# Rotary halves of four heads in one tile, in a hybrid attention and retention layer

**Trace summary.** One profiled execution on the slowest core, in us unless ns is written; L12 is line 12 of the kernel. 1 busy time (PEld: TensorE's weight loads), 2 busy tenths in 40 slices (PEclk: granted clock), 3 DMA queues, 4 the chain that ended last, 5 costly groups with the idle time before them and its releaser, 6 DMA issues.

```text
span 2073.0 us, 44753 instructions; the slowest of 8 cores (2056.2 to 2073.0 us)
## 1 busy us (share of the span) xinstructions
PE 1816.6 (88%) x13530; PEld 981.4 (47%) x13776; DVE 1121.9 (54%) x2649; ACT 1035.3 (50%) x2113; POOL 442.3 (21%) x421
## 2 busy tenths in 40 slices
PE   3657778988899999999969898999989998999799
PEld 2334335544554455545535445444555455555344
DVE  4558736575747355563556557474566626342322
ACT  3356435536754657647534355445565465555211
POOL 2120142213021321123012220123212230221122
PEclk9878999999999999999989999999999999999999
DMA  9986797959241444324434353524443244223442
GB/s 159 131 205 123 171 208 178 203 141 264 95 172 65 162 174 154 123 89 160 152 132 143 121 177 107 191 81 165 175 153 124 101 140 167 83 102 103 163 144 100
DMA packets 91041, 300.65 MB, mean 145 GB/s; under 512 B 10528, under 2 KB 50496, under 8 KB 66112
## 3 DMA queue, kind: packets, MB, share of 16 engines
q1 hardware_dynamic: 46224, 261.87, 35.8%
q0 software_dynamic: 44592, 35.93, 13.4%
HBM read 290.13 MB, written 43.57 MB: 161 GB/s over the span
## 4 chain that ended last, share of the span: by engine, by line
PE 67%; DVE 13%; issue 9%; DMA 5%; ACT 3%; POOL 1%; DVEq 1%; SPq 0%; ACTq 0%; POOLq 0%; another core or an unknown queue 0%
PE pb L1127 19%; PE pb L1143 19%; PE pb L991 6%; PE pb L866 6%; PE pb L1110 5%; PE pb L921 4%; PE pb L1031 4%; DMA sb_xr<-x 2%; DMA sb_WS<-w_down 2%; PE pb L848 1%; DVE sb_rw L1414 1%; DVE sb_rw L1422 1%; ACT sb_PT L1300 1%; PE pb L999 1%; DMA wcache<-sb_WS 1%
## 5 line engine op out<-in xcount | busy, mean ns | idle before, releaser
L1300 ACT ACTIVATE sb_PT<-pb 128x512 bf16<-128x512 f32 (+2 forms) x832 | 437.8, 576 | 232.6 <-PE pb L1031 154.1
L1143 PE MATMUL pb<-sb_WS,sb_actT 128*128 128x512 bf16 x1982 | 465.6, 381 | 24.4 <-DVE sb_rw L1414 6.4
L1127 PE MATMUL pb<-sb_T8h,sb_WS 128*128 128x512 bf16 x1990 | 465.6, 381 | 13.7 <-DVE sb_T8h L1400 5.8
L1780 POOL TENSOR_TENSOR sb_actT<-sb_relu_t 128x512 bf16<-128x512 f32 x256 | 276.1, 1081 | 666.1 <-ACT sb_relu_t L1334 665.3
L1677 DVE TENSOR_TENSOR sb_xh<-sb_xh,pb 128x512 f32<-128x512 f32 x256 | 174.7, 685 | 344.8 <-PE pb L1143 344.2
L1143 PEld LDWEIGHTS pb<-sb_WS,sb_actT 128*128 128x128 bf16 x2048 | 193.4, 98 | 236.6 <-issue 29.1
L1127 PEld LDWEIGHTS pb<-sb_T8h,sb_WS 128*128 128x128 bf16 x2048 | 195.1, 98 | 232.1 <-issue 19.4
L1334 ACT ACTIVATE sb_relu_t<-pb 128x512 f32<-128x512 f32 x256 | 152.2, 598 | 287.7 <-PE pb L1127 269.8
L991 PE MATMUL pb<-sb_QT,sb_ksT 128*128 128x512 bf16 (+3 forms) x595 | 189.2, 350 | 8.7 <-ACT sb_QT L1309 4.4
L866 PE MATMUL pb<-sb_T8x,sb_WS 128*128 128x512 bf16 x686 | 172.5, 394 | 26.8 <-DMA sb_WS<-wcache 6.9
L1031 PE MATMUL pb<-sb_vs_aug,sb_PT 128*128 128x65 bf16 x2176 | 160.1, 194 | 17.4 <-ACT sb_PT L1300 12.4
(11 more groups left out here) (180 smaller groups left out, 2510.8 us busy)
## 6 DMA issues: line engine op xcount, KB each, us to landing
sb_WS<-wcache SPq DMA_DIRECT2D x168, 1024.0 KB, 5.7
sb_xr<-x SPq DMA_DIRECT2D x64, 512.0 KB, 4.2
wcache<-sb_WS SPq DMA_DIRECT2D x25, 1024.0 KB, 10.2
out<-sb_xh SPq DMA_DIRECT2D x32, 512.0 KB, 3.1
sb_WS<-w_in POOLq DMA_DIRECT2D x10, 1024.0 KB, 16.5
sb_WS<-w_up POOLq DMA_DIRECT2D x8, 1024.0 KB, 17.0
sb_WS<-w_down POOLq DMA_DIRECT2D x8, 1024.0 KB, 14.8
sb_WS<-wcache SPq DMA_DIRECT2D x6, 560.0 KB, 4.5
```

Source lines behind the costliest of these rows:

```text
L1127: mm = pe.matmul(bank[b], w[:, kc, fs * 128:(fs + 1) * 128], T8["h"][:, kc, :], start=kc == 0, stop=kc == 7, skip_group_check=True)
L1143: mm = pe.matmul(bank[b], actT[:, i, t * 128:(t + 1) * 128], w[:, i, :], start=i == 0, stop=i == 7, skip_group_check=True)
L1300: act.activation(PT[slot][:, lo:hi], bank[b][:, lo:hi], AF.Exp, scale=0.125).then_inc(*up("act_exp"))
L1780: pool.tensor_tensor(actT[:, i, :], relu_t[fs % 2], relu_t[fs % 2], ALU.mult).then_inc(*up("pool_up"))
```

**Old kernel.**

| what | us |
|---|---|
| time, median of 3 (range) | 2075.28 (2072.95 to 2079.45) |
| span of the profiled execution, slowest core (all cores) | 2073.0 (2056.2 to 2073.0) |
| TensorE (PE) busy, matmuls | 1816.6 (88%) |
| VectorE (DVE) busy | 1121.9 (54%) |
| ScalarE (ACT) busy | 1035.3 (50%) |
| GpSimd (POOL) busy | 442.3 (21%) |
| share of the chain that ended last | PE 67%, DVE 13%, issue 9%, DMA 5%, ACT 3% |

**Task.**

```python
xn = rms_norm(h, ln1_w)                      # 2048 x 1024 per sequence
q, kc, vc, ks, vs, kw, vw, gates, rq, rk, rv, rg = split(xn @ w_in)
q  = rope(rms_norm(q, q_norm_w), pos)        # 8 heads of 64
k* = rope(rms_norm(k*, k_norm_w), pos)       # kc, ks, kw: 2 heads of 64 each
rq = rope(rq, pos); rk = rope(rk, pos) / 8   # retention: 4 heads of 64
o_nsa = g0 * compressed + g1 * selected(top 8 blocks) + g2 * window(256)
o_ret = silu(rg) * group_norm(retention(rq, rk, rv))
h = h + concat(o_nsa, o_ret) @ w_out
h = h + square(relu(rms_norm(h, ln2_w) @ w_up)) @ w_down

def rope(x, pos):                            # half = 32
    x1, x2 = x[..., :half], x[..., half:]
    return concat([x1 * cos - x2 * sin, x2 * cos + x1 * sin])
```

**Patch.** Columns of `w_in` are reordered on the host so that a tile of q, rq or rk holds the first (A) or the second (B) 32 features of four heads, and one pair of tiles holds the halves of ks and kw. The rotation of a pair is eight VectorE operations (six for rk) into a staging tile `turned`; eight DMAs of 32 partitions, issued by ACT, take its 32-row parts to `QT`, `ksT`/`kwT`, `rqx` or `rkT`. The norm of a pair is two accumulated matmuls and one Ln and Exp. The kc tile keeps its rotation matmul. `mneg` and `selbias` take less SBUF; `selbias` is loaded by POOL.

```diff
-          ("rn", m, 5), ("rot", m, 5), ("wuse", ("R", m)), ("proj", m, 7), ("rn", m, 6), ("rot", m, 6),
-          ("proj", m, 8), ("rot", m, 7), ("proj", m, 9), ("rot", m, 8), ("proj", m, 10), ("wfree", ("R", m)),
-          ("rot", m, 9), ("rot", m, 10)]
+          ("rn", m, "q1"), ("mv", m, "q0"), ("wuse", ("R", m)), ("proj", m, 7), ("rot", m, "q1"),
+          ("proj", m, 8), ("proj", m, 9), ("mv", m, "q1"), ("rot", m, "rq"), ("proj", m, 10), ("wfree", ("R", m)),
+          ("mv", m, "rq"), ("rot", m, "rk"), ("mv", m, "rk")]
...
+        elif kind == "mv":                                  # planner's clocks
+            self.put(self.get("turned", n, st[2]) + 3.0, "roped", n, st[2])
...
+                    for i, j in enumerate(js):              # PE, rn
+                        mm = pe.matmul(bank[b], onesb if name == "kc" else ones4, sqb[j % 2], start=i == 0,
+                                       stop=i == len(js) - 1, skip_group_check=True)
...
+                elif kind == "mv":                          # ACT
+                    _, n, name = st
+                    act.wait_ge(*tok["turned", n, name])
...
+                    elif name[0] == "q":
+                        g = int(name[1])
+                        m, mg = divmod(2 * n + g - 3, 2)
+                        if m >= 0:
+                            act.wait_ge(*tok["scored", "s", m, mg])
+                        for half in range(2):
+                            for r in range(4):
+                                act.dma_start(QT[32 * half:32 * half + 32, qslot(n, g) + r, :],
+                                             turned[32 * r:32 * r + 32, half, :]).then_inc(*up("mv_" + name, 16))
+                        tok["roped", n, name] = at("mv_" + name)
...
+                    tok["moved",] = tok["roped", n, name]
...
+                elif kind == "rot":                         # DVE
+                    _, n, name = st
+                    ja, jb = PAIRS[name]
+                    first, second = qnb[ja % 3], qnb[jb % 3]
+                    dve.wait_ge(*tok["qn", n, ja])
+                    dve.wait_ge(*tok["turn_last",])
+                    dve.tensor_tensor(ru, first, cos, ALU.mult)
+                    dve.tensor_tensor(rv2, first, sin, ALU.mult).then_inc(*up("dve_rope"))
+                    tok["qn_read", ja % 3] = at("dve_rope")
+                    dve.wait_ge(*tok["qn", n, jb])
+                    dve.tensor_tensor(rw, second, sin, ALU.mult).then_inc(*up("dve_rope"))
+                    dve.wait_ge(*at("dve_rope"))
...
+                        dve.tensor_tensor(ru, ru, rw, ALU.subtract).then_inc(*up("dve_rope"))
                         dve.wait_ge(*at("dve_rope"))
...
+                        dve.tensor_tensor(rw, second, cos, ALU.mult).then_inc(*up("dve_rope"))
+                        tok["qn_read", jb % 3] = with_cos = at("dve_rope")
+                        if ("moved",) in tok:
+                            dve.wait_ge(*tok["moved",])
...
+                            dve.tensor_tensor(turned[:, 0, :], ru, rs[i], ALU.mult)
+                        dve.wait_ge(*with_cos)
+                        dve.tensor_tensor(rv2, rv2, rw, ALU.add).then_inc(*up("dve_rope"))
+                        dve.wait_ge(*at("dve_rope"))
...
+                            dve.tensor_tensor(turned[:, 1, :], rv2, rs[i], ALU.mult).then_inc(*up("dve_rope"))
+                            tok["rs_read", i] = at("dve_rope")
+                    tok["turned", n, name] = tok["turn_last",] = at("dve_rope")
```

More of the change, by code:

```diff
@@ L35, in _consts @@
     c["c_ones"] = on
+    on4 = np.zeros((128, 128), np.float32)
+    for h in range(4):
+        on4[32 * h:32 * h + 32, 32 * h:32 * h + 32] = 1.0 / 64
+    c["c_ones4"] = on4
     half = 32
@@ L71, in _consts @@
     valid = jb[None, :] <= cur[:, None]
-    bias = np.where(forced, 1.0e4, np.where(valid, 0.0, -1.0)).astype(np.float32)
+    bias = np.where(forced, 16384.0, np.where(valid, 0.0, -1.0)).astype(np.float32)
     c["c_selbias"] = np.ascontiguousarray(bias.reshape(16, 128, 32).transpose(1, 0, 2))
@@ L82, in _consts @@
     xi = np.exp(lg[:, None] * (i[None, :] + 1.0))
[L83 to L87, removed]
+    c["c_xi"] = np.repeat(xi, 32, axis=0).astype(np.float32)
     gam = np.zeros((128, 2), np.float64)
@@ L93, in _consts @@
     return c
[L96 to L99, removed]
+TASKS = ("kc", "kA", "kB", "q0A", "q0B", "q1A", "q1B", "rqA", "rqB", "rkA", "rkB")
+TKEY = {"kc": "B", "kA": "C", "kB": "C", "q0A": "A", "q0B": "A", "q1A": "A", "q1B": "A",
+        "rqA": "R", "rqB": "R", "rkA": "R", "rkB": "R"}
+WCOL = {"kc": 2, "kA": 3, "kB": 4, "q0A": 0, "q0B": 1, "q1A": 0, "q1B": 1}
+PAIRS = {"k": (1, 2), "q0": (3, 4), "q1": (5, 6), "rq": (7, 8), "rk": (9, 10)}
 PROJ_KEYS = ("B", "C", "CK", "CV", "A", "R", "E", "F")
@@ L223, in needs @@
         if key == "CK":
[L224 removed]
+            o += [("rot", n, "kc"), ("vc", n)]
             if n == 0:
@@ L238, in needs @@
         o += [("cmp3", n), ("cmp2", n, 0), ("gate2", n), ("kvg", n, 3)]
-        o += [("rot", n, j) for j in (1, 2, 3 + 2 * g, 4 + 2 * g)]
+        o += [("mv", n, "k"), ("mv", n, f"q{g}")]
     if kind == "ret":
@@ L242, in needs @@
         if s == 0 and p == 0:
-            o += [("rot", n, j) for j in (7, 8, 9, 10)]
+            o += [("mv", n, "rq"), ("mv", n, "rk")]
         if p == 2:
@@ L253, in needs @@
         o += [("T", n, "x", t) for t in range(4)]
-    if kind == "rot" and TASKS[st[2]][0] == "q":
-        m, mg = divmod(2 * n + (st[2] - 3) // 2 - 3, 2)
+    if kind == "mv" and st[2][0] == "q":
+        m, mg = divmod(2 * n + int(st[2][1]) - 3, 2)
         if m >= 0:
@@ L262, in needs @@
             o.append(("pv", n - 1, 1, 3, "c", 0, True, True))
-        if kind == "rot" and st[2] >= 7:
+        if kind == "mv" and st[2][0] == "r":
             o.append(("ret", n - 1, 3, 3))
@@ L275, in needs @@
     if n >= 2:
-        if kind in ("tail", "kvg") or kind == "rot" and st[2] in (1, 2):
+        if kind in ("tail", "kvg") or kind == "mv" and st[2] == "k":
             k = len(pieces_of("s", (n - 2) % NCH_FULL)) - 1
@@ L389, in step @@
         elif kind == "rn":
-            b, done = self.dense(0.22, self.get("sq", n, st[2]))
+            js = PAIRS.get(st[2], (0,))
+            b, done = self.dense(0.22 * len(js), *(self.get("sq", n, j) for j in js))
             done = self.run("act", 0.7, done)
@@ L393, in step @@
             self.put(self.run("act", 0.65), "rs", n, st[2])
[L394 to L397, removed]
+        elif kind == "rot" and st[2] == "kc":
+            b, done = self.dense(0.22, self.get("qn", n, 0))
+            self.run("dve", 0.72, self.get("qn", n, 0))
             done = self.run("dve", 0.72, done)
             self.put(done, *b)
[L400 to L403, removed]
+            self.put(done, "qn_read", 0)
+            self.put(self.run("dve", 3.3, self.get("rs", n, "kc")), "roped", n, "kc")
+        elif kind == "rot":
+            ja, jb = PAIRS[st[2]]
+            self.put(self.run("dve", 1.4, self.get("qn", n, ja)), "qn_read", ja % 3)
+            self.put(self.run("dve", 2.1, self.get("qn", n, jb)), "qn_read", jb % 3)
+            ready = self.get("rs", n, st[2]) if st[2][0] != "r" else 0.0
+            self.put(self.run("dve", 0.8 if st[2] == "rk" else 2.1, ready), "turned", n, st[2])
+        elif kind == "mv":
+            self.put(self.get("turned", n, st[2]) + 3.0, "roped", n, st[2])
         elif kind in ("rv", "rg"):
@@ L424, in step @@
                 self.bank("F")
-            rows = self.get("vc", n) if st[2] else self.get("roped", n, 0)
+            rows = self.get("vc", n) if st[2] else self.get("roped", n, "kc")
             b, done = self.dense(0.95, rows, self.get("w", ("CV" if st[2] else "CK", n)))
@@ L449, in step @@
             if stage == "c" and r == 0:
-                ready = [self.get("cmp2", n, 0)] + [self.get("roped", n, j) for j in (1, 2, 3 + 2 * g, 4 + 2 * g)]
+                ready = [self.get("cmp2", n, 0), self.get("roped", n, "k"), self.get("roped", n, f"q{g}")]
             if stage == "s" and k == 0:
@@ L492, in step @@
                 if p < 2:
-                    ready += [self.get("roped", n, j) for j in (7, 8, 9, 10)]
+                    ready += [self.get("roped", n, "rq"), self.get("roped", n, "rk")]
                 elif p == 2:
@@ L665, in build @@
         onesb = sb("onesb", [128, 128], BF16)
+        ones4 = sb("ones4", [128, 128], BF16)
         cos = sb("cos", [128, CH], F32)
@@ L723, in build @@
         rw = sb("rw", [128, CH], F32)
+        rv2 = sb("rv2", [128, CH], F32)
+        turned = sb("turned", [128, 2, CH], BF16)
         ge = [sb(f"ge{i}", [128, CH], F32) for i in range(2)]
@@ L740, in build @@
         thr = sb("thr", [128, 4], F32)
-        mneg = [sb(f"mneg{i}", [128, 4, 128], BF16) for i in range(2)]
+        mneg = [sb(f"mneg{i}", [128, 224], BF16) for i in range(2)]
         rd = sb("rd", [128, 4], F32)
@@ L882, in pe_program @@
```

(147 more changed lines are left out.)

89 lines of the change are left out of this document (23 added, 66 removed).

**Forecast.** The prediction took TensorE to bound the kernel, busy 1816.6 of 2073.0 us. It summed 2075 - 30 (TensorE) - 5 (VectorE) + 22 (TensorE idle in the transfer bursts) = 2062 us, range 2025 to 2105 us.

**Effect.** Change in run time: +6.8%.

The changed kernel takes 2220.0 us (median of 4 runs, 2213.88 to 2224.77) against 2077.36 us for the kernel before in the same runs. The ratio on record is 1.0676, 95% interval 1.0638 to 1.0713: 6.8% slower, where 0.6% faster was forecast (2062 against 2075 us).

The account below looks back on a forecast made before the run.

Parts of the forecast that it names:

- What was to be removed: In the projection steps: ten of eleven rotation matmuls a chunk save 30 us on TensorE, fewer VectorE passes 5 us.
- The cost of beginning a transfer: On ScalarE's queue: 320 transfers at 0.33 to 0.43 us hold it 106 to 138 us, in 40 bursts of about 3 us.
- What a burst costs TensorE: TensorE runs ahead in three score and three dense banks, idling 0.3 to 0.8 us a burst, 12 to 32 us.
- VectorE's wait for the transfer before: VectorE waits for the previous transfer to land, above all where the next rotation follows at once; no size given.
- The other side: TensorE, in step with attention's exponentials, stands half of each 3 us burst, 60 us: 2100 us; slower by over 0.3%: chance 0.38.

**Why the prediction was wrong.**

**What was to be removed: right in sum.** The forecast was 30 us from ten of eleven rotation matmuls a chunk on TensorE and 5 us from VectorE, 35 us together. With the transfers and their waits left out, the rest of the change ran in 2036.66 us, 0.9812 of the kernel before (0.9795 to 0.9829): 39 us. No run parts the two terms. The new order of steps, which the forecast did not price, is in those 39 us and is no loss that shows.

**The cost of beginning a transfer: mis-sized by 1.6 to 2.** The time that beginning a transfer holds ScalarE was taken from SyncE's loads of 128 partitions, 0.33 to 0.43 us, and put at 106 to 138 us in all, in bursts of about 3 us. In the same trace the second of two such loads took up to 0.70 us. The transfers of 32 partitions took 0.61 us each (median), and the forty bursts of eight, 5.0 to 7.0 us long, held ScalarE for 219 us.

**What a burst costs TensorE: the step that failed.** The forecast had 0.3 to 0.8 us of TensorE idle a burst, 12 to 32 us, because three score banks and three dense banks let it run ahead. The transfers cost about 179 us (1.0676 less 0.9812 of 2077 us), 4.5 us a burst. Against its busy share ahead of the bursts (171.6 of 200 us), TensorE lost 67 us in them and 46 us in the three microseconds behind them, 2.8 us a burst. The banks do let it run ahead, but for some two microseconds: summed over the forty bursts it was busy for 29.7 of 40 us in the first microsecond, 23.5 in the third and 7.7 in the sixth. In the first three it lost 0.5 us a burst, what the forecast had for the whole; the bursts went on for two to four more. In one of them TensorE stopped because the next step in its order needed an exponential, and stood for 6.0 us though eight matmuls of a projection, which read no exponential, stood behind it.

**Main cause: ScalarE's sequencer, held for 219 us, starves TensorE.** With the same 320 transfers begun by SyncE, at the same places and after the same waits, the kernel took 2052.23 us, 0.9879 of before; 166 of the 179 us were gone. This took the waits ahead of the transfers out of ScalarE's queue as well, and VectorE's waits for their landing fell from 129 to 45.5 us. Two more runs set the waits apart. With a second staging tile VectorE's waits were gone but for 0.7 us, and 134 of the 179 us remained. With only the first of each eight transfers begun, ScalarE was held for 21 us and the kernel took 2049.25 us (a single run), though ScalarE still stood 22 us for VectorE and VectorE 52.5 us for landings. And 320 transfers of no use, begun by ScalarE in the kernel before, made it 75 us slower (1.0361). The Trainium skill's *DMA: Bandwidth & Descriptors*, section "Issuing engines are not separate DMA queues", says that beginning DMAs on several engines saves only the sequencer's time, usually small beside the transfer. Here that time was 0.61 us against 1.9 us to landing for the halves of q, and moving it to another engine took away nearly the whole cost, as it had fallen on a queue that TensorE follows closely.

**VectorE's wait for the transfer before: named, not priced.** The forecast said that VectorE waits for the transfers before to land, and put no time to it. It was 129 us in the trace. A second staging tile took it away and won 46 us (1.0457 against 1.0676), so it is about a quarter of the cost and not its main part; with SyncE beginning the transfers the single tile stayed, and all transfers together cost only 14 us (0.9879 against 0.9812).

**The clock: left out.** The pauses are paid twice. Over the forty bursts the mean granted clock fell from 0.97 ahead of a burst to 0.76 in the three microseconds behind it; eight matmuls that took 1.89 us took 3.57 us behind a burst, at the lower of the two levels. TensorE's mean clock went from 0.968 to 0.929, and its busy time rose by 45 us although 80 matmuls were gone; idle time rose by 104 us. Between the change without transfers and the one with two staging tiles, which run the same matmuls and have them all on record, idle time grew by 85 us (209 to 294) and busy time by 45 us (1826.4 to 1871.3).

**The other side**, the forecast's way to a slower kernel, was half of each burst of 3 us lost, 2100 us. TensorE was indeed idle for 98 of the 219 us in the bursts, near a half, but at bursts twice as long as thought; the idle and slow stretch behind each burst and VectorE's waits were not in it.

What stays open: with two staging tiles the transfers still cost 134 us, the spare ones in the kernel before 75 us for about the same time held (214 and 219 us). ScalarE's waits for VectorE ahead of the bursts were only 10 us there, so they do not make most of the difference of 59 us; whether the places in the order do was not tried.

**What to carry to other kernels.**

Price a DMA twice: its landing, and the time that it holds the queue that begins it, which the engine's busy time does not show; look for the sequencer's entry in the chain of waits. Let a queue begin transfers whose other work nobody follows closely: here SyncE turned a loss of 6.8% into a gain of 1.2% with nothing else changed. Mind the length of one unbroken hold: here TensorE ran on for some two microseconds and lost more with each further one. Whether the same transfers, spread out among ScalarE's other work, would have cost less was not tried. Count a pause of TensorE with the slow stretch behind it.

**What the runs showed of the hardware.**

Beginning a transfer of 32 partitions and 32 KB took about as long on SyncE (0.59 us median) as on ScalarE (0.61 us), and longer than beginning the weight loads of the kernel before, nearly all of 1 MB, at 0.32 us on SyncE (median of 174): bytes alone do not set it. Begun by SyncE the halves of q took 5.0 us to land, begun by ScalarE 1.9 us (medians), and the kernel was 166 us faster all the same.
